# Weighted expert rows added into one row per token in memory, in a trunk layer with a grouped top-2 MoE

## The chip, the cores and the metric

One core of a Trainium2 chip. The metric is the device time of one execution in microseconds (us), lower is better.

## The reference, cut to what matters

Two inputs (512 sample tokens and 128 prompt tokens, width 1024) go through one trunk layer: an mLSTM scan, a Fourier mix, a residual with a layer norm, and then a mixture of 16 experts of which each token takes two. All is float32.

```python
def grouped_top2_moe(h, w_router, b_router, w_gate, w_up, w_down):
    probs = jax.nn.softmax((h @ w_router).astype(jnp.float32) + b_router, axis=-1)
    ...
    w = top_v / jnp.sum(top_v, axis=-1, keepdims=True)
    ...
    y = jnp.zeros_like(h)
    for e in range(N_EXPERTS):
        a = jax.nn.silu(h @ w_gate[e]) * (h @ w_up[e])
        y = y + combine[..., e:e + 1] * (a @ w_down[e])
    return y
...
    x = layer_norm(ALPHA * x + gate1 * (merged @ w_out), ln1_g, ln1_b)
    h2 = x * (1 + scale2) + shift2
    y2 = grouped_top2_moe(h2, w_router, b_router, w_gate, w_up, w_down)
    x = layer_norm(ALPHA * x + gate2 * y2, ln2_g, ln2_b)
```

## The kernel before

The 640 tokens are five tiles of 128. After the router, every (token, expert) pair gets a slot, the slots of an expert are padded to tiles of 128 rows, and a loop runs over the tiles in the order of the experts: GpSimd gathers the tile's 128 rows of `h2_d` by an indirect load, TensorE turns them and does gate, up and down in three products of high and low halves, ScalarE copies the result out of PSUM and stores the tile, unweighted, in its own rows of `y_d`. Each expert's 6 MB of weights are loaded by SyncE into one raw buffer each for gate, up and down, which come free when ScalarE and VectorE have split them. A tile's down product is done one step late, behind the next tile's gate and up. After the last tile, ten indirect loads fetch each token's two rows from `y_d`, TensorE combines them with diagonal matrices of the two weights, VectorE multiplies by the gate and adds the residual, ScalarE takes mean and variance, VectorE normalises, and SyncE stores.

Of the kernel before, what the change touches and what calls it, by code (L numbers as in the profile page):

```python
# [15 lines left out]
F32 = mybir.dt.float32  # L16
F32R = mybir.dt.float32r
I32 = mybir.dt.int32
# [43 lines left out]
def build(nc, a):  # L62
    ctx = ExitStack()
    with ctx:
# [3 lines left out]
        def pb(name):  # L68
            return ctx.enter_context(nc.psum_tensor(name, [P, 512], F32))
# [6 lines left out]
        h2_d = nc.dram_tensor("h2_d", (T, D), F32, kind="Internal").ap()  # L76

        y_d = nc.dram_tensor("y_d", ((SLOT_TILES + MAX_TILES) * P, D), F32, kind="Internal").ap()
# [100 lines left out]
        in_tile = r2[:, 3328:3588].rearrange("p (n j) -> p n j", j=ROW_TILES)  # L179
# [7 lines left out]
        NC = P + 2 * ROW_TILES + 2 * NT  # L187
# [3 lines left out]
        tok_f = const_f[:, P + 2 * ROW_TILES:NC]  # L191
# [16 lines left out]
        yg = [[zf[:, (2 * t + k) * 1024:(2 * t + k + 1) * 1024] for k in range(2)] for t in range(NT)]  # L208

        fin_w = r1[:, 0:2 * NT * P].rearrange("p (n q) -> p n q", q=P)  # L210
# [24 lines left out]
        slot_f, wtok, end_row = (late[:, 10 * n:10 * n + 10].rearrange("p (k t) -> p k t", k=2) for n in range(3))  # L235
        fin_mean, fin_sq, alpha_rstd = (late[:, 30 + NT * n:30 + NT * n + NT] for n in range(3))
        slot_i = late[:, 45:55].bitcast(I32)
        slot_tok = late[:, 56:56 + ROW_TILES].bitcast(I32)
        tok_cell = late[:, 82:83].bitcast(I32)
# [15 lines left out]
        bank = [pb(f"bank{n}") for n in range(8)]  # L255
# [127 lines left out]
        yg_loaded = [sem(f"yg_loaded{t}") for t in range(NT)]  # L383
        fin_diag = sem("fin_diag")
        fin_mm = sem("fin_mm")
        fin_scaled = sem("fin_scaled")
        fin_in = sem("fin_in")
# [23 lines left out]
        def _(sp):  # L411
# [47 lines left out]
            with sp.Fori(LATE_ADA // 2 + 1, N_ZB) as i:  # L459
# [3 lines left out]
            sp.dma_start(y_d[E * P:SLOT_TILES * P, :].rearrange("(p r) (c n) -> p (r c) n", p=P, n=P),  # L463
                         zeros[:, :].unsqueeze(1).to_broadcast([P, (SLOT_TILES - E) * KT, P])).then_inc(y_stored, 16)
# [58 lines left out]
            for tt in range(NT):  # L523
                if tt == NT - 1:

                    sp.wait_ge(o_mm, 2 * NT)
                    load_gate_up(0, which=(1,))
                    load_down(0)
                sp.wait_ge(h2_ready, 2 * tt + 2)
                sp.dma_start(h2_d[tt * P:(tt + 1) * P, :], h2[:, tt, :]).then_inc(h2_stored, 16)  # L530
# [8 lines left out]

            for tt in range(NL):  # L540
                sp.wait_ge(out_ready, tt + 1)
                sp.dma_start(a["y_sample"][0, tt * P:(tt + 1) * P, :], yg[tt][1]).then_inc(out_stored, 16)
            for n in range(2):
                half = slice(n * 512, (n + 1) * 512)
                sp.wait_ge(out_ready, NL + n + 1)
                sp.dma_start(a["y_prompt"][0, :, half], yg[NL][1][:, half]).then_inc(out_stored, 16)
# [7 lines left out]
        def _(pool):  # L554
# [46 lines left out]

            pool.wait_ge(hT_ready, KT)
# [19 lines left out]
            nc.gpsimd.iota(const_i[:, P + 2 * ROW_TILES:NC], pattern=[[0, 2], [P, NT]], base=0, channel_multiplier=1).then_inc(pool_chain, 1)  # L622
            chain[0] += 4
# [3 lines left out]
            pool.wait_ge(h2_stored, 16 * NT)  # L627
# [7 lines left out]

            nc.gpsimd.indirect_dma_start(hg, None, h2_d, bass.IndirectOffsetOnAxis(ap=slot_tok[:, 0:1], axis=0)).then_inc(hg_full, 16)
            last_one = last_of_all(pool)

            with pool.Fori(1, SLOT_TILES) as j:
                with pool.If(j < last_one + 1):  # L640
                    pool.wait_ge(hg_full, 16 * j)
                    pool.wait_ge(hg_turned, 2 * j)
                    gather(j)

            pool.wait_ge(y_stored, 16 * last_one + 48)
            pool.sem_inc(waited, 1)
            for tt in range(NT):
                for k in range(2):
                    nc.gpsimd.indirect_dma_start(yg[tt][k], None, y_d[0:SLOT_TILES * P, :], bass.IndirectOffsetOnAxis(ap=slot_i[:, k * NT + tt:k * NT + tt + 1], axis=0)).then_inc(yg_loaded[tt], 16)
# [3 lines left out]
        def _(act):  # L653
# [236 lines left out]
            def store_y(n):  # L890

                act.wait_ge(down_mm, n)
                act.wait_ge(y_stored, 16 * n)
                A(y_sb[:, 0:512], bank[5][:, :], ACT.Copy).then_inc(y_out, 1)
                A(y_sb[:, 512:D], bank[6][:, :], ACT.Copy).then_inc(y_out, 1)
                act.wait_ge(y_out, 2 * n)
                act.dma_start(y_d[bass.ds(P * n - P, P), :], y_sb).then_inc(y_stored, 16)
# [54 lines left out]
            rows_high(0)  # L952
            expert(0, 0, last, first=True)
# [5 lines left out]
            for n in range(2):  # L959
                act.wait_ge(end_out, n + 1)  # L960
                act.dma_start(y_d[bass.ds(P * last, P), n * 512:n * 512 + 512], y_end[:, n * 512:n * 512 + 512]).then_inc(y_stored, 16)
            for tt in range(NT):
                y = yg[tt][0]
                act.wait_ge(fin_in, tt + 1)
                then(A(fin_junk, y, ACT.Identity, scale=-1.0 / D, accum_out=fin_mean[:, tt:tt + 1]))
                then(A(fin_junk, y, ACT.Square, bias=fin_mean[:, tt:tt + 1], accum_out=fin_sq[:, tt:tt + 1]))
                A(rstd[:, tt:tt + 1], fin_sq[:, tt:tt + 1], ACT.Sqrt, scale=1.0 / D, bias=eps_col[:, 0:1]).then_inc(std_ready, 1)
# [3 lines left out]
        def _(pe):  # L971
# [435 lines left out]
            spin(18, 6)  # L1407
# [25 lines left out]
            pe.wait_ge(fin_diag, 2 * NT)  # L1433
            spin(44, 2)
            for tt in range(NT):
                pe.wait_ge(yg_loaded[tt], 32)
                if tt >= 2:
                    pe.wait_ge(fin_scaled, tt - 1)
                for n in range(2):
                    for k in range(2):  # L1440
                        last = MM(bank[2 * (tt % 2) + n][:, :], fin_w[:, k * NT + tt, :], yg[tt][k][:, n * 512:(n + 1) * 512], start=(k == 0), stop=(k == 1))
                    last.then_inc(fin_mm, 1)
# [3 lines left out]
        def _(dve):  # L1446
# [532 lines left out]
            then(V.tensor_copy(slot_i[:, :], slots))  # L1979
# [3 lines left out]
            V.tensor_copy(slot_tok[:, :], bank[7][:, 0:ROW_TILES]).then_inc(table_ready, 1)  # L1983
            split_low(g_hl, g_raw, g_hi, g_lo, 0, halves=(1,))
            split_low(u_hl, u_raw, u_hi, u_lo, 0, halves=(0,))
            for k, top in enumerate((0, 2)):
                then(V.tensor_tensor(rs[:, 8 + k, :], rs[:, top, :], rs[:, 7, :], ALU.mult))
                then(V.tensor_reduce(wtok[:, k, :], rs[:, 8 + k, :].rearrange("p (t g) -> p t g", g=EG), AX, ALU.add))  # L1988

# [60 lines left out]
            last = first_last(dve)  # L2050
            split_low(u_hl, u_raw, u_hi, u_lo, 0, halves=(1,))
            rows_low(0)
# [12 lines left out]
            for k in range(2):  # L2065
                for tt in range(NT):
                    V.tensor_scalar(fin_w[:, k * NT + tt, :], ident[:, :], wtok[:, k, tt:tt + 1], None, ALU.mult).then_inc(fin_diag, 1)
            for n in range(2):
                dve.wait_ge(down_mm, last + 1 + n)
                V.tensor_copy(y_end[:, n * 512:n * 512 + 512], bank[n][:, :]).then_inc(end_out, 1)  # L2070
            dve.wait_ge(rows2_loaded, 64)

            def combined(tt):

                c = 0 if tt < NL else 1
                y = yg[tt][0]
                for n in range(2):
                    half = slice(n * 512, (n + 1) * 512)
                    dve.wait_ge(fin_mm, 2 * tt + n + 1)
                    last = V.tensor_tensor(y[:, half], bank[2 * (tt % 2) + n][:, :], rows2[:, G2L + c, half], ALU.mult)  # L2080
                last.then_inc(fin_scaled, 1)
                dve.wait_ge(fin_scaled, tt + 1)
                V.tensor_tensor(y, y, xr[:, tt, :], ALU.add).then_inc(fin_in, 1)

            combined(0)
            for tt in range(NT):
                if tt + 1 < NT:
                    combined(tt + 1)
                y, out = yg[tt]
                dve.wait_ge(std_ready, FIN_SEEN + tt + 1)  # L2090
                then(V.reciprocal(rstd[:, tt:tt + 1], rstd[:, tt:tt + 1]))
                then(V.scalar_tensor_tensor(out=out, in0=y, scalar=fin_mean[:, tt:tt + 1], in1=rows2[:, LN2G, :], op0=ALU.add, op1=ALU.mult))
                for half in ((slice(0, D),) if tt < NT - 1 else (slice(0, 512), slice(512, D))):
                    V.scalar_tensor_tensor(out=out[:, half], in0=out[:, half], scalar=rstd[:, tt:tt + 1], in1=rows2[:, LN2B, half], op0=ALU.mult, op1=ALU.add).then_inc(out_ready, 1)
# [42 lines left out]
```

## Time and profile before

| what | before |
|---|---|
| time, median of 3 runs (lowest to highest) | 1140.11 us (1139.37 to 1140.6) |
| span of the profiled execution | 1142.2 us |
| busy: PE / PEld / DVE | 95% / 81% / 62% |
| busy: ACT / POOL | 42% / 8% |
| moved by DMA | 216.22 MB, mean 189 GB/s |

PE is TensorE's matmuls, PEld its weight loads, DVE VectorE, ACT ScalarE, POOL GpSimd and SP SyncE; a q behind an engine's name is its queue. Busy is the share of the span in which an engine has an instruction at work; an average over stages with different limits. The chain of waits is followed back from the last instruction, at each step to what released it.

### The profile page before, as it was taken

How to read it: one execution, taken by the hardware profiler on the slowest of the kernel's cores; microseconds unless marked ns; L12 is line 12 of the kernel's file. 1: busy time of each engine (PE TensorE's matmuls, PEld its weight loads, DVE VectorE, ACT ScalarE, POOL GpSimd, SP SyncE). 2: the span in 40 equal slices, each digit the busy share in tenths (PEclk: the TensorE clock that was granted, in tenths of full speed). 3: DMA queues.
4: the chain of work that ended last, by engine and by line, in shares of the span. 5: the costliest groups of instructions: out<-in, count | busy, mean ns of one | idle time of the engine just before them, and what ended most of it. 6: DMA issues, size and time to landing. Idle time of an engine off the chain costs nothing.

```text
span 1142.2 us, 15919 instructions
## 1 busy us (share of the span) xinstructions
PE 1086.4 (95%) x6040; PEld 926.4 (81%) x6041; DVE 711.9 (62%) x1022; ACT 476.3 (42%) x594; POOL 88.4 (8%) x106
## 2 busy tenths in 40 slices
PE   5999999999999999999899999989999999999994
PEld 1688989999999996666789988887888787788871
DVE  4899886411222114466766557588378889888838
ACT  1632121123243223322642120224468888888815
POOL 3000000000000000000002110010011112122030
PEclk8999999999999999999999999889999999999998
DMA  8755522212212262203440062433679999999864
GB/s 348 304 196 210 222 92 76 97 35 80 86 37 75 75 201 74 74 0 92 158 165 1 1 252 98 167 119 131 284 297 386 392 393 400 402 388 414 361 226 162
DMA packets 41345, 216.22 MB, mean 189 GB/s; under 512 B 3505, under 2 KB 18077, under 8 KB 29129
## 3 DMA queue, kind: packets, MB, share of 16 engines
q1 hardware_dynamic: 33529, 189.04, 43.2%
q0 software_dynamic: 4448, 14.88, 3.8%
q10 hardware_dynamic: 3316, 11.58, 2.6%
q8 instruction: 36, 0.59, 0.2%
q14 instruction: 16, 0.13, 0.0%
HBM read 193.94 MB, written 21.55 MB: 189 GB/s over the span
## 4 chain that ended last, share of the span: by engine, by line
PE 66%; DVE 13%; DMA 11%; ACT 5%; issue 3%; SPq 0%; ACTq 0%; DVEq 0%; POOL 0%; POOLq 0%
PE bank L984 18%; PE bank L985 18%; PE bank L986 18%; DMA z<-w_gate_rows 9%; PE bank L1134 2%; DVE g_hl L1891 2%; ACT g_hl L853 2%; PE bank L975 2%; DVE z L1478 1%; PE bank L1044 1%; PE bank L1153 1%; DVE r L1710 1%; PE bank L1301 1%; DVE r L1707 1%; ACT r L789 1%
## 5 line engine op out<-in xcount | busy, mean ns | idle before, releaser
L984 PE MATMUL bank<-hT_hi,w_hl 128*128 128x320 f32 x704 | 218.5, 310 | 0.0
L985 PE MATMUL bank<-hT_lo,w_hl 128*128 128x320 f32 x704 | 217.5, 309 | 0.0
L986 PE MATMUL bank<-hT_hi,w_hl 128*128 128x320 f32 x704 | 217.5, 309 | 0.0
L1461 DVE TENSOR_TENSOR w_hl<-r,w_hl 128x1024 fp32r<-128x1024 f32 x52 | 63.2, 1222 | 139.2 <-ACT w_hl L672 139.2
L984 PEld LDWEIGHTS bank<-hT_hi,w_hl 128*128 128x128 f32 x704 | 132.1, 188 | 6.2 <-issue 6.0
L985 PEld LDWEIGHTS bank<-hT_lo,w_hl 128*128 128x128 f32 x704 | 132.2, 188 | 0.0
L986 PEld LDWEIGHTS bank<-hT_hi,w_hl 128*128 128x128 f32 x704 | 132.2, 188 | 0.0
L672 ACT ACTIVATE w_hl<-r 128x1024 fp32r<-128x1024 f32 x52 | 54.2, 1052 | 93.5 <-PE bank L986 93.5
L1891 DVE TENSOR_TENSOR g_hl<-z,g_hl 128x2048 fp32r<-128x2048 f32 x32 | 72.0, 2288 | 25.6 <-ACT g_hl L853 25.6
L1891 DVE TENSOR_TENSOR d_hl<-z,d_hl 128x2048 fp32r<-128x2048 f32 x30 | 67.4, 2289 | 16.5 <-ACT d_hl L853 16.5
L1552 DVE SCALAR_TENSOR_TENSOR z<-z,cond 128x512 f32<-128x512 f32 x112 | 75.4, 738 | 0.0
L1891 DVE TENSOR_TENSOR u_hl<-z,u_hl 128x2048 fp32r<-128x2048 f32 x32 | 71.8, 2284 | 1.2 <-DVE a_col L1988 1.0
L709 ACT ACTIVATE z<-bank,cols 128x320 f32 (+1 forms) x44 | 23.3, 529 | 101.3 <-PE bank L986 101.2
L853 ACT ACTIVATE u_hl<-z 128x2048 fp32r<-128x2048 f32 x32 | 59.5, 1911 | 12.0 <-DMA z<-w_up_rows 12.0
L853 ACT ACTIVATE g_hl<-z 128x2048 fp32r<-128x2048 f32 x32 | 59.6, 1910 | 10.3 <-DMA z<-w_gate_rows 10.3
L984 PE MATMUL bank<-g_hl,hgT_hl 128*128 128x512 f32 x144 | 57.5, 400 | 4.7 <-DVE hgT_hl L1993 3.6
L853 ACT ACTIVATE d_hl<-z 128x2048 fp32r<-128x2048 f32 x30 | 55.8, 1909 | 9.0 <-DMA z<-w_down_rows 6.4
L984 PE MATMUL bank<-u_hl,hgT_hl 128*128 128x512 f32 x144 | 57.6, 400 | 0.0
L986 PE MATMUL bank<-g_hl,hgT_hl 128*128 128x512 f32 x144 | 57.0, 396 | 0.0
L985 PE MATMUL bank<-g_hl,hgT_hl 128*128 128x512 f32 x144 | 56.7, 394 | 0.0
L986 PE MATMUL bank<-u_hl,hgT_hl 128*128 128x512 f32 x144 | 56.3, 391 | 0.0
L985 PE MATMUL bank<-u_hl,hgT_hl 128*128 128x512 f32 x144 | 56.2, 390 | 0.0
(365 smaller groups left out, 2254.2 us busy)
## 6 DMA issues: line engine op xcount, KB each, us to landing
z<-w_gate_rows SPq DMA_DIRECT2D x16, 2048.0 KB, 11.6
z<-w_up_rows SPq DMA_DIRECT2D x16, 2048.0 KB, 11.2
z<-w_down_rows SPq DMA_DIRECT2D x16, 2048.0 KB, 11.1
r<-w_in_blocks SPq DMA_DIRECT2D x26, 1024.0 KB, 4.7
z<-w_ada_blocks SPq DMA_DIRECT2D x8, 2048.0 KB, 8.7
y_d<-r ACTq DMA_DIRECT2D x17, 512.0 KB, 11.3
y_d<-zeros SPq DMA_DIRECT2D x1, 4608.0 KB, 19.5
r<-w_ada_blocks SPq DMA_DIRECT2D x4, 1024.0 KB, 8.3
```

Source lines behind the costliest of these rows:

```text
L672: A(w[:, f % 2, 0], raw[f // 2][:, :, (f % 2) * P:(f % 2 + 1) * P], ACT.Copy).then_inc(w_hi, 1)
L709: first_half = A(z[:, bass.ds(4 * b + f, 1), 0:TH].rearrange("p a t -> p (a t)"), bank[2 * (f % 2)][:, 0:TH], ACT.Sigmoid if gate else ACT ...
L789: last = A(v, v, ACT.Identity, scale=rstd4[:, tt, h:h + 1], bias=mv4[:, tt, h, 1:2])
L853: A(hl[:, 0, b * n:(b + 1) * n], w[:, b * 2048:(b + 1) * 2048].rearrange("p (k n) -> p k n", k=n), ACT.Copy).then_inc(hi, 1)
L975: return nc.tensor.transpose(out, in_, ident[0:rows, 0:rows])
L984: MM(dst, sta(0), mov(0), start=start, stop=False)
L985: MM(dst, sta(0), mov(1), start=False, stop=False)
L986: return MM(dst, sta(1), mov(0), start=False, stop=stop)
L1134: last = MM(bank[s][:, :], z[:, ZK + 2 * h + b, s * P:(s + 1) * P], z[:, ZQ + 2 * h + b, 0:TL], start=(b == 0), stop=(b == 1))
L1461: V.tensor_tensor(w[:, f % 2, 1], raw[f // 2][:, :, (f % 2) * P:(f % 2 + 1) * P], w[:, f % 2, 0].bitcast(F32), ALU.subtract).then_inc(w_lo, 1)
L1552: V.scalar_tensor_tensor(out=acc, in0=ada_ring[s][:, k, :], scalar=col, in1=acc, op0=ALU.mult, op1=ALU.add).then_inc(ada_dve, 1)
L1891: V.tensor_tensor(hl[:, 1, b * n:(b + 1) * n], w[:, b * 2048:(b + 1) * 2048].rearrange("p (k n) -> p k n", k=n), hl[:, 0, b * n:(b + 1) * ...
```

## The change

Slot weights get their own table: ten small matmuls give `slot_w`, a weight for every row of every tile, and ScalarE multiplies by it while it copies a tile out of PSUM (VectorE does it for the last tile). The tile is no longer stored in rows of its own: GpSimd issues an indirect store with addition, which adds the 128 rows to the rows of their tokens in `y_acc`, zeroed early in the kernel. Padding rows point at 128 spare rows, each at its own, in `h2_d` (zeros) and in `y_acc`; before they all pointed at token 0. Additions wait for one another, and GpSimd issues the gather of tile m+3 ahead of the addition of tile m. In the tail five plain loads on SyncE's queue take the place of the ten indirect ones, and VectorE multiplies what they bring by the gate. TensorE adds the residual and that product in PSUM with the identity, in pairs of banks that ScalarE and VectorE then read; matmuls that only kept TensorE at work ahead of the tail are gone, and one square root is moved ahead of the norm. Some of the splits of expert 0's weights move behind the weight table and the first rows.

```diff
         def pb(name):
-            return ctx.enter_context(nc.psum_tensor(name, [P, 512], F32))
+            return ctx.enter_context(nc.psum_tensor(name, [P, 1024], F32))
...
         mod_d = nc.dram_tensor("mod_d", (2, 6 * D), F32, kind="Internal").ap()
-        h2_d = nc.dram_tensor("h2_d", (T, D), F32, kind="Internal").ap()
-
-        y_d = nc.dram_tensor("y_d", ((SLOT_TILES + MAX_TILES) * P, D), F32, kind="Internal").ap()
+        h2_d = nc.dram_tensor("h2_d", (P + T, D), F32, kind="Internal").ap()
+
+        y_acc = nc.dram_tensor("y_acc", (P + T, D), F32, kind="Internal").ap()
...
         G2L, G2C, LN2G, LN2B = range(4)
-        yg = [[zf[:, (2 * t + k) * 1024:(2 * t + k + 1) * 1024] for k in range(2)] for t in range(NT)]
-
-        fin_w = r1[:, 0:2 * NT * P].rearrange("p (n q) -> p n q", q=P)
+        yt = [zf[:, 2 * t * 1024:(2 * t + 1) * 1024] for t in range(NT)]
+        out = [zf[:, (2 * t + 1) * 1024:(2 * t + 2) * 1024] for t in range(NT)]
         fin_junk = zf[:, 10240:11264]
...
         late = a_col[:, :, :].rearrange("p t g -> p (t g)")
-        slot_f, wtok, end_row = (late[:, 10 * n:10 * n + 10].rearrange("p (k t) -> p k t", k=2) for n in range(3))
+        slot_f, wtok = (late[:, 10 * n:10 * n + 10].rearrange("p (k t) -> p k t", k=2) for n in range(2))
         fin_mean, fin_sq, alpha_rstd = (late[:, 30 + NT * n:30 + NT * n + NT] for n in range(3))
-        slot_i = late[:, 45:55].bitcast(I32)
-        slot_tok = late[:, 56:56 + ROW_TILES].bitcast(I32)
-        tok_cell = late[:, 82:83].bitcast(I32)
+        slot_tok = late[:, 50:80].bitcast(I32)
+        tok_cell, add_cell = (late[:, 82 + n:83 + n].bitcast(I32) for n in range(2))
+        slot_w = late[:, 84:116]
         em_col = sb("em_col", [P, NT, GR])
...
-        bank = [pb(f"bank{n}") for n in range(8)]
+        two_banks = [pb(f"bank{n}") for n in range(4)]
+        bank = [two_banks[n // 2][:, n % 2 * 512:n % 2 * 512 + 512] for n in range(8)]
...
             sp.wait_ge(pool_setup, 3)
-            sp.dma_start(y_d[E * P:SLOT_TILES * P, :].rearrange("(p r) (c n) -> p (r c) n", p=P, n=P),
-                         zeros[:, :].unsqueeze(1).to_broadcast([P, (SLOT_TILES - E) * KT, P])).then_inc(y_stored, 16)
+            sp.dma_start(y_acc[P:P + T, :].rearrange("(p r) (c n) -> p (r c) n", p=P, n=P),
+                         zeros[:, :].unsqueeze(1).to_broadcast([P, NT * KT, P])).then_inc(h2_stored, 16)
+            sp.dma_start(h2_d[0:P, :].rearrange("p (c n) -> p c n", n=P), zeros[:, :].unsqueeze(1).to_broadcast([P, KT, P])).then_inc(h2_stored, 16)
             sp.wait_ge(w_used, NZ)
...
                 sp.wait_ge(h2_ready, 2 * tt + 2)
-                sp.dma_start(h2_d[tt * P:(tt + 1) * P, :], h2[:, tt, :]).then_inc(h2_stored, 16)
+                sp.dma_start(h2_d[P + tt * P:P + (tt + 1) * P, :], h2[:, tt, :]).then_inc(h2_stored, 16)
...
+            sp.wait_ge(all_added, 1)
+            for tt in range(NT):
+                sp.dma_start(yt[tt], y_acc[P + tt * P:P + (tt + 1) * P, :]).then_inc(yt_loaded[tt], 16)
             for tt in range(NL):
                 sp.wait_ge(out_ready, tt + 1)
-                sp.dma_start(a["y_sample"][0, tt * P:(tt + 1) * P, :], yg[tt][1]).then_inc(out_stored, 16)
+                sp.dma_start(a["y_sample"][0, tt * P:(tt + 1) * P, :], out[tt]).then_inc(out_stored, 16)
             for n in range(2):
...
                 sp.wait_ge(out_ready, NL + n + 1)
-                sp.dma_start(a["y_prompt"][0, :, half], yg[NL][1][:, half]).then_inc(out_stored, 16)
+                sp.dma_start(a["y_prompt"][0, :, half], out[NL][:, half]).then_inc(out_stored, 16)
             sp.wait_ge(out_stored, 16 * (NT + 1))
...
+            pool.wait_ge(pool_setup, 3)
+            nc.gpsimd.dma_start(y_acc[0:P, :].rearrange("p (c n) -> p c n", n=P), zeros[:, :].unsqueeze(1).to_broadcast([P, KT, P])).then_inc(y_stored, 16)
             pool.wait_ge(hT_ready, KT)
...
             nc.gpsimd.iota(const_i[:, P + ROW_TILES:P + 2 * ROW_TILES], pattern=[[1, ROW_TILES]], base=1, channel_multiplier=0).then_inc(pool_chain, 1)
-            nc.gpsimd.iota(const_i[:, P + 2 * ROW_TILES:NC], pattern=[[0, 2], [P, NT]], base=0, channel_multiplier=1).then_inc(pool_chain, 1)
-            chain[0] += 4
+            nc.gpsimd.iota(const_i[:, P + 2 * ROW_TILES:NC - 1], pattern=[[0, 2], [P, NT]], base=P, channel_multiplier=1).then_inc(pool_chain, 1)
+            nc.gpsimd.iota(const_i[:, NC - 1:NC], pattern=[[0, 1]], base=0, channel_multiplier=1).then_inc(pool_chain, 1)
+            chain[0] += 5
             pool.wait_ge(pool_chain, chain[0])
...
             pool.wait_ge(table_ready, 1)
-            pool.wait_ge(h2_stored, 16 * NT)
+            pool.wait_ge(h2_stored, 16 * (NT + 2))
             pool.wait_ge(o_mm, 2 * NT)
...
+            def next_rows(j):
+                pool.wait_ge(hg_full, 16 * j)
+                pool.wait_ge(hg_turned, 2 * j)
+                gather(j)
+
+            def add_rows(m, end=False):
+                pool.wait_ge(y_stored, 16 * m + 16)
+                nc.gpsimd.tensor_copy(add_cell[:, :], slot_tok[:, bass.ds(m, 1)]).then_inc(add_cell_ready, 1)
+                pool.wait_ge(add_cell_ready, m + 1)
+                if end:
+                    pool.wait_ge(end_out, 2)
+                else:
+                    pool.wait_ge(y_out, 2 * m + 2)
+                pool.sem_inc(waited, 1)
+                nc.gpsimd.indirect_dma_start(y_acc, bass.IndirectOffsetOnAxis(ap=add_cell[:, :], axis=0), y_end if end else y_sb, None,
+                                             compute_op=ALU.add).then_inc(y_stored, 16)
+
             nc.gpsimd.indirect_dma_start(hg, None, h2_d, bass.IndirectOffsetOnAxis(ap=slot_tok[:, 0:1], axis=0)).then_inc(hg_full, 16)
...
-            with pool.Fori(1, SLOT_TILES) as j:
-                with pool.If(j < last_one + 1):
-                    pool.wait_ge(hg_full, 16 * j)
-                    pool.wait_ge(hg_turned, 2 * j)
-                    gather(j)
-
-            pool.wait_ge(y_stored, 16 * last_one + 48)
-            pool.sem_inc(waited, 1)
-            for tt in range(NT):
-                for k in range(2):
-                    nc.gpsimd.indirect_dma_start(yg[tt][k], None, y_d[0:SLOT_TILES * P, :], bass.IndirectOffsetOnAxis(ap=slot_i[:, k * NT + tt:k * NT + tt + 1], axis=0)).then_inc(yg_loaded[tt], 16)
+            for j in range(1, 3):
+                next_rows(j)
+            with pool.Fori(0, SLOT_TILES - 1) as m:
+                with pool.If(m < last_one):
+                    with pool.If(m + 2 < last_one):
+                        next_rows(m + 3)
+                    add_rows(m)
+            add_rows(last_one, end=True)
+            pool.wait_ge(y_stored, 16 * last_one + 32)
+            pool.sem_inc(all_added, 1)
...
                 act.wait_ge(y_stored, 16 * n)
-                A(y_sb[:, 0:512], bank[5][:, :], ACT.Copy).then_inc(y_out, 1)
-                A(y_sb[:, 512:D], bank[6][:, :], ACT.Copy).then_inc(y_out, 1)
-                act.wait_ge(y_out, 2 * n)
-                act.dma_start(y_d[bass.ds(P * n - P, P), :], y_sb).then_inc(y_stored, 16)
+                weight = slot_w[:, bass.ds(n - 1, 1)]
+                A(y_sb[:, 0:512], bank[5][:, :], ACT.Copy, scale=weight).then_inc(y_out, 1)
+                A(y_sb[:, 512:D], bank[6][:, :], ACT.Copy, scale=weight).then_inc(y_out, 1)
...
             rows_high(0)
+            act.wait_ge(slot_w_mm, 1)
+            then(A(slot_w[:, 0:ROW_TILES], bank[6][:, 0:ROW_TILES], ACT.Copy))
             expert(0, 0, last, first=True)
...
             expert(E - 1, lo, last)
-            for n in range(2):
-                act.wait_ge(end_out, n + 1)
-                act.dma_start(y_d[bass.ds(P * last, P), n * 512:n * 512 + 512], y_end[:, n * 512:n * 512 + 512]).then_inc(y_stored, 16)
+            A(fin_sq[:, 0:1], eps_col[:, 0:1], ACT.Sqrt).then_inc(std_ready, 1)
+            act.wait_ge(std_ready, FIN_SEEN + 1)
             for tt in range(NT):
-                y = yg[tt][0]
-                act.wait_ge(fin_in, tt + 1)
+                y = two_banks[(tt + 1) % 4][:, :]
+                act.wait_ge(fin_mm, tt + 1)
                 then(A(fin_junk, y, ACT.Identity, scale=-1.0 / D, accum_out=fin_mean[:, tt:tt + 1]))
...
             last = first_last(pe)
-            spin(18, 6)
+            pe.wait_ge(routing_in, 3)
+            for n in range(2 * NT):
+                last_w = MM(bank[6][:, 0:ROW_TILES], in_row_r[:, n, :].bitcast(F32), in_tile_w[:, n, :], start=(n == 0), stop=(n == 2 * NT - 1))
+            last_w.then_inc(slot_w_mm, 1)
+            spin(10, 5)
             turn_rows(0)
...
                 down(last + 1, E - 1, end=True)
-            pe.wait_ge(fin_diag, 2 * NT)
-            spin(44, 2)
+            pe.wait_ge(x1_ready, NT)
+
+            def residual(tt):
+                for n in range(2):
+                    MM(two_banks[(tt + 1) % 4][:, n * 512:n * 512 + 512], ident[:, :], xr[:, tt, n * 512:n * 512 + 512], start=True, stop=False)
+
+            residual(0)
+            pe.wait_ge(std_ready, FIN_SEEN + 1)
+            residual(1)
+            residual(2)
+            pe.wait_ge(end_out, 2)
+            residual(3)
             for tt in range(NT):
-                pe.wait_ge(yg_loaded[tt], 32)
-                if tt >= 2:
-                    pe.wait_ge(fin_scaled, tt - 1)
+                if tt == NT - 1:
+                    pe.wait_ge(fin_read, 1)
+                    residual(tt)
+                pe.wait_ge(fin_scaled, tt + 1)
                 for n in range(2):
-                    for k in range(2):
-                        last = MM(bank[2 * (tt % 2) + n][:, :], fin_w[:, k * NT + tt, :], yg[tt][k][:, n * 512:(n + 1) * 512], start=(k == 0), stop=(k == 1))
-                    last.then_inc(fin_mm, 1)
+                    last = MM(two_banks[(tt + 1) % 4][:, n * 512:n * 512 + 512], ident[:, :], yt[tt][:, n * 512:n * 512 + 512], start=False, stop=True)
+                last.then_inc(fin_mm, 1)
...
             dve.wait_ge(dve_chain, chain[0])
-            then(V.tensor_copy(slot_i[:, :], slots))
             then(V.reciprocal(rs[:, 7, :], rs[:, 4, :]))
...
             dve.wait_ge(routing_mm, 2)
-            V.tensor_copy(slot_tok[:, :], bank[7][:, 0:ROW_TILES]).then_inc(table_ready, 1)
-            split_low(g_hl, g_raw, g_hi, g_lo, 0, halves=(1,))
-            split_low(u_hl, u_raw, u_hi, u_lo, 0, halves=(0,))
+            V.tensor_scalar(slot_tok[:, 0:ROW_TILES], bank[7][:, 0:ROW_TILES], own_row, None, ALU.max).then_inc(table_ready, 1)
             for k, top in enumerate((0, 2)):
...
                 then(V.tensor_reduce(wtok[:, k, :], rs[:, 8 + k, :].rearrange("p (t g) -> p t g", g=EG), AX, ALU.add))
+            V.tensor_tensor(in_tile_w, in_tile, along(wtok[:, :, :].rearrange("p k t -> p (k t)"), ROW_TILES), ALU.mult).then_inc(routing_in, 1)
+            split_low(g_hl, g_raw, g_hi, g_lo, 0, halves=(1,))
+            split_low(u_hl, u_raw, u_hi, u_lo, 0, halves=(0,))
...
             last = first_last(dve)
+            rows_low(0)
             split_low(u_hl, u_raw, u_hi, u_lo, 0, halves=(1,))
-            rows_low(0)
             dve.wait_ge(ln1b_scaled, 1)
...
             expert(E - 1, lo, last)
-            for k in range(2):
-                for tt in range(NT):
-                    V.tensor_scalar(fin_w[:, k * NT + tt, :], ident[:, :], wtok[:, k, tt:tt + 1], None, ALU.mult).then_inc(fin_diag, 1)
             for n in range(2):
                 dve.wait_ge(down_mm, last + 1 + n)
-                V.tensor_copy(y_end[:, n * 512:n * 512 + 512], bank[n][:, :]).then_inc(end_out, 1)
+                V.tensor_tensor(y_end[:, n * 512:n * 512 + 512], bank[n][:, :], slot_w[:, bass.ds(last, 1)].to_broadcast([P, 512]), ALU.mult).then_inc(end_out, 1)
             dve.wait_ge(rows2_loaded, 64)
-
-            def combined(tt):
-
-                c = 0 if tt < NL else 1
-                y = yg[tt][0]
-                for n in range(2):
-                    half = slice(n * 512, (n + 1) * 512)
-                    dve.wait_ge(fin_mm, 2 * tt + n + 1)
-                    last = V.tensor_tensor(y[:, half], bank[2 * (tt % 2) + n][:, :], rows2[:, G2L + c, half], ALU.mult)
-                last.then_inc(fin_scaled, 1)
-                dve.wait_ge(fin_scaled, tt + 1)
-                V.tensor_tensor(y, y, xr[:, tt, :], ALU.add).then_inc(fin_in, 1)
-
-            combined(0)
             for tt in range(NT):
-                if tt + 1 < NT:
-                    combined(tt + 1)
-                y, out = yg[tt]
-                dve.wait_ge(std_ready, FIN_SEEN + tt + 1)
+                dve.wait_ge(yt_loaded[tt], 32)
+                V.tensor_tensor(yt[tt], yt[tt], rows2[:, G2L if tt < NL else G2C, :], ALU.mult).then_inc(fin_scaled, 1)
+            for tt in range(NT):
+                dve.wait_ge(std_ready, FIN_SEEN + tt + 2)
                 then(V.reciprocal(rstd[:, tt:tt + 1], rstd[:, tt:tt + 1]))
-                then(V.scalar_tensor_tensor(out=out, in0=y, scalar=fin_mean[:, tt:tt + 1], in1=rows2[:, LN2G, :], op0=ALU.add, op1=ALU.mult))
+                V.scalar_tensor_tensor(out=out[tt], in0=two_banks[(tt + 1) % 4][:, :], scalar=fin_mean[:, tt:tt + 1], in1=rows2[:, LN2G, :], op0=ALU.add, op1=ALU.mult).then_inc(fin_read, 1)
+                dve.wait_ge(fin_read, tt + 1)
                 for half in ((slice(0, D),) if tt < NT - 1 else (slice(0, 512), slice(512, D))):
-                    V.scalar_tensor_tensor(out=out[:, half], in0=out[:, half], scalar=rstd[:, tt:tt + 1], in1=rows2[:, LN2B, half], op0=ALU.mult, op1=ALU.add).then_inc(out_ready, 1)
+                    V.scalar_tensor_tensor(out=out[tt][:, half], in0=out[tt][:, half], scalar=rstd[:, tt:tt + 1], in1=rows2[:, LN2B, half], op0=ALU.mult, op1=ALU.add).then_inc(out_ready, 1)
...
 _INS = ["x_prompt", "x_sample", "state_C", "state_n", "state_m", "c", "c_ctx", "w_in", "b_in", "w_a", "w_b", "w_out",
```

## Rows read from the trace of the kernel before

**Rows 1.** The chain of waits, middle of the MoE loop: start us, us, what
```profile
870.90 11.89 DMA z<-w_gate_rows
...
1019.06 11.48 DMA z<-w_gate_rows
```
**Rows 2.** Stretch late in the loop: us, busy us by engine, TensorE clock, DMA share, GB/s
```profile
1040.00:1080.00 40.00, 40.00 (x191) 33.03 (x191) 35.62 (x23) 34.70 (x30) 3.88 (x2) 1.00 1.01 410
```
**Rows 3.** The chain of waits, the tail
```profile
1103.10 5.49 DMA z<-y_d,a_col
...
1126.40 1.21 DVE z L2080 x2
...
1131.57 1.21 DVE z L2080 x2
...
1134.06 1.16 ACT z L965 x2
1135.24 1.25 ACT z L966 x2
```

More of the change, by code:

```diff
@@ L178, in build @@
         tile_ge = r2[:, 1664:1924].rearrange("p (n j) -> p n j", j=ROW_TILES)
-        in_tile = r2[:, 3328:3588].rearrange("p (n j) -> p n j", j=ROW_TILES)
+        in_tile = r2[:, 3712:3972].rearrange("p (n j) -> p n j", j=ROW_TILES)
+        in_tile_w = r2[:, 1024:1284].rearrange("p (n j) -> p n j", j=ROW_TILES)
         in_row_r = at("in_row_r", [P, 2 * NT, P], R2_AT + 4 * 2048)
@@ L185, in build @@
         tile_f, row_f = r2[:, 3600:3610], r2[:, 3616:3626]
-        NC = P + 2 * ROW_TILES + 2 * NT
+        NC = P + 2 * ROW_TILES + 2 * NT + 1
         const_i = zf[:, 22528:22528 + NC].bitcast(I32)
@@ L190, in build @@
         row_less, tile_first, tile_next = const_f[:, 0:P], const_f[:, P:P + ROW_TILES], const_f[:, P + ROW_TILES:P + 2 * ROW_TILES]
-        tok_f = const_f[:, P + 2 * ROW_TILES:NC]
+        tok_f, own_row = const_f[:, P + 2 * ROW_TILES:NC - 1], const_f[:, NC - 1:NC]
         g_hl = at("g_hl", [P, 2, KT, DE], Z_AT)
@@ L382, in build @@
         end_out = sem("end_out")
-        yg_loaded = [sem(f"yg_loaded{t}") for t in range(NT)]
-        fin_diag = sem("fin_diag")
+        yt_loaded = [*ada_first_full, ada_end_full[0]]
+        slot_w_mm = sem("slot_w_mm")
+        add_cell_ready = sem("add_cell_ready")
+        all_added = sem("all_added")
         fin_mm = sem("fin_mm")
         fin_scaled = sem("fin_scaled")
-        fin_in = sem("fin_in")
+        fin_read = sem("fin_read")
         out_ready = sem("out_ready")
```

## The prediction

> The change acts in two places, with opposite signs.
>
> In the tail VectorE sets the pace: the chain of waits passes the gate multiplication of successive token tiles at 1126.40 and 1131.57, 5.17 us apart [rows 3]. The change gives the residual to TensorE, so the longest work per tile becomes ScalarE's two passes, 1.16 + 1.25 us, with the square root and gaps about 2.9 us. Over four further tiles that is 4 x 2.3 = 9 us less. The first tile reaches ScalarE about 2 us sooner, for lack of an addition and of a table load. The way there hardly shortens: the old first rows landed at 1103.10 + 5.49 = 1108.6 [rows 3], and the last addition must wait for the one before it, land, and release the plain loads. Tail: 11 us less.
>
> In the MoE loop the chain hangs on the gate weights: from 870.90 to 1019.06 it shows nine of their loads, one in 18.5 us [rows 1]. One expert with one tile moves 6.3 MB of weights and 0.52 MB each of gather and store, 7.34 MB, or 396 GB/s; the best stretch shows 410 with the DMA engines wholly busy [rows 2]. An addition must also read what it adds to. With 0.52 MB more, 7.86 MB at 410 GB/s take 19.2 us, 0.7 us more per cycle; over nine cycles 6 to 7 us are given back, as TensorE has no more than half a microsecond of slack per tile to hide them. The weight table and the new order ahead of the loop cost about nothing.
>
> The sum is 11 - 7 = 4 us less: 1136 us.
>
> The strongest way to the other side: additions cost the queues far more than a plain store and hold up the gathers that share GpSimd's queue, so each of the nine cycles grows by over 2 us, and the kernel ends at 1149 us.
>
> I predict 1136 us, 1125 to 1151; faster 0.58, within 0.2% 0.12, slower 0.30.

## The result, and the profile after

| what | before | after |
|---|---|---|
| time, median (lowest to highest), 20 runs each | 1140.66 us (1136.71 to 1147.0) | 1146.35 us (1141.39 to 1152.13) |
| ratio, 95% interval | | 1.0044 [1.0031, 1.0057] |
| span of the profiled execution | 1142.2 us | 1145.4 us |
| busy: PE / PEld / DVE | 95% / 81% / 62% | 95% / 80% / 62% |
| busy: ACT / POOL | 42% / 8% | 42% / 11% |
| moved by DMA | 216.22 MB | 212.53 MB |

The change makes the kernel slower by 0.44%, 5 to 6 us. A ledger by landmarks of the two traces says where (each difference is the start of the later landmark less that of the earlier one; the slot table is its copy by VectorE, a product is VectorE's gate times up of one tile, of which there are 18):

| stretch | before | after | difference |
|---|---|---|---|
| start to the slot table | 758.36 | 761.33 | +2.97 |
| slot table to the first product | 22.54 | 28.10 | +5.56 |
| first to last product (the loop) | 304.81 | 305.08 | +0.27 |
| last product to the end of the last copy from PSUM | 13.11 | 13.13 | +0.02 |
| from there to ScalarE's first pass of the norm | 15.54 | 18.79 | +3.25 |
| from there to the end of the span | 27.84 | 18.97 | -8.87 |
| sum | 1142.2 | 1145.4 | +3.20 |

The lines that answer to [rows 1]: the chain of waits in the middle of the loop of the kernel after (start us, us, what). Up to 959.70 it passes through the up weights, whose loads come (959.70 - 885.94) / 4 = 18.4 us apart, hardly other than before. From 977.64 on it passes through six additions, (1069.33 - 977.64) / 5 = 18.3 us apart: ScalarE waits until one has landed before it writes the next tile into the same buffer.

```profile
885.94 12.01 DMA z<-w_up_rows
...
959.70 12.16 DMA z<-w_up_rows
...
977.64 13.34 DMA y_acc<-r,a_col
...
1069.33 13.36 DMA y_acc<-r,a_col
```

To [rows 2], the same window of the kernel after (stretch, length, busy us of PE, PEld, DVE, ACT and POOL, clock, DMA share, GB/s). In the row of before TensorE is busy for all of the 40.00 us; here it is for 39.23, and the last column has 394 in place of 410:

```profile
1040.00:1080.00 40.00, 39.23 (x184) 31.92 (x183) 34.81 (x22) 34.02 (x30) 13.68 (x8) 1.00 1.02 394
```

To [rows 3], the chain of the tail of the kernel after. Two additions land one after the other, 6.2 us each, then the plain loads; after that VectorE's tiles come 2.7 us apart, where [rows 3] has 5.17. The window shows the four first matmuls behind the loads at a granted clock of 0.50; TensorE had been idle for 8.77 us ahead of them. Four like them at a clock of 1.00, at 1133.56, take 1.88 us.

```profile
1103.75 6.22 DMA y_acc<-r,a_col
1110.39 0.51 issue
1111.13 6.10 DMA y_acc<-r,a_col
1117.30 3.87 DMA z<-y_acc
1121.27 1.24 DVE z L2111
1122.54 3.80 PE bank L1481 x4
1126.43 1.12 ACT z L991 x2
...
1129.34 1.29 DVE z L2115
...
1132.05 1.29 DVE z L2115
```

```profile
1122.50:1126.40 3.90, 3.86 (x5) 1.79 (x6) 3.81 (x4) 0.00 (x0) 0.00 (x0) 0.50 0.73 299
```

The largest loss is ahead of the loop. The timeline of the kernel before, from the slot table to the first product (start us, us, engine, line; in brackets idle time and what ended it). SyncE's load of the next gate weights (SPq) waits for the first gathered rows, so it starts when they are there or later; TensorE turns them (L975) 0.15 us later.

```profile
764.62 2.29 DVE L1891 TENSOR_TENSOR u_hl<-z,u_hl 128x2048 fp32r<-128x2048 f32 x1 [0.96 <-DVE a_col L1988]
765.04 0.33 SPq L514 DMA_DIRECT2D z<-w_gate_rows  x1
765.19 1.04 PE L975 MATMUL bank<-ident,z 128*128 128x128 f32 x8
...
780.90 0.69 DVE L1998 TENSOR_TENSOR r<-r,bank 128x512 f32<-128x512 f32 x1 [0.20 <-DVE r L2057]
```

The same of the kernel after. The rows are there by 766.27, but TensorE is in the weight table (L1435) and then in its filling matmuls (L1361) and turns them only at 771.51. The split of u (DVE L1931 at 774.36) now runs behind the rows and not while they are awaited.

```profile
762.81 4.47 PE L1435 MATMUL bank<-r,in_row_r 128*128 128x26 f32 x20 [1.59 <-DVE r L2026]
...
766.27 0.33 SPq L518 DMA_DIRECT2D z<-w_gate_rows  x1
...
767.10 4.62 PE L1361 MATMUL bank<-ones,before 128*128 128x128 f32 x20
...
771.51 1.42 PE L1001 MATMUL bank<-ident,z 128*128 128x128 f32 x8
...
774.36 2.28 DVE L1931 TENSOR_TENSOR u_hl<-z,u_hl 128x2048 fp32r<-128x2048 f32 x1
...
789.43 0.69 DVE L2038 TENSOR_TENSOR r<-r,bank 128x512 f32<-128x512 f32 x1 [0.20 <-DVE r L2097]
```

Windows of the kernel after over the table, the filling matmuls (which only keep TensorE at work) and the first 12 matmuls of tile 1 (columns as above): the granted clock is 0.50 in all three, the lower level, 1.2 GHz.

```profile
762.80:767.10 4.30, 4.29 (x21) 4.29 (x21) 4.30 (x2) 0.00 (x0) 0.12 (x1) 0.50 0.41 122
767.10:771.50 4.40, 4.40 (x21) 4.40 (x22) 0.06 (x1) 0.00 (x0) 0.00 (x0) 0.50 0.96 343
790.70:796.10 5.40, 5.33 (x13) 4.17 (x14) 5.01 (x4) 0.00 (x0) 0.00 (x0) 0.50 0.10 42
```

In the kernel before the clock falls in the same place, behind 1.20 us of idle time, but what runs at 0.50 there is filling matmuls while the rows are still on their way, and the clock is up again before they are turned:

```profile
759.45:762.80 3.35, 3.35 (x15) 3.35 (x16) 3.35 (x2) 0.00 (x0) 2.19 (x1) 0.50 0.19 27
762.80:765.20 2.40, 2.40 (x23) 2.40 (x23) 1.34 (x6) 0.00 (x0) 0.00 (x0) 0.98 0.48 181
```

### The profile page after: what moved, and what is told of

Read it like the earlier page. It is cut to its first block, busy times and chain, and to the rows that moved or that the text cites. A ratio compares the mean times of both kernels' runs of the same rounds, so it can differ in the third digit from the quotient of the medians.

```text
span 1145.4 us, 15824 instructions
## 1 busy us (share of the span) xinstructions
PE 1083.7 (95%) x5956; PEld 921.8 (80%) x5957; DVE 705.6 (62%) x1002; ACT 476.4 (42%) x595; POOL 127.0 (11%) x134
## 2 busy tenths in 40 slices
DMA packets 37568, 212.53 MB, mean 186 GB/s; under 512 B 3442, under 2 KB 14942, under 8 KB 25354
## 4 chain that ended last, share of the span: by engine, by line
PE 65%; DMA 15%; DVE 11%; ACT 5%; issue 3%; SPq 1%; DVEq 0%; POOLq 0%; ACTq 0%; POOL 0%
PE bank L1010 17%; PE bank L1012 16%; PE bank L1011 16%; DMA y_acc<-r,a_col 8%; DMA z<-w_up_rows 5%; PE bank L1160 2%; DVE u_hl L1931 2%; ACT u_hl L879 2%; DMA z<-x_cols 2%; PE bank L1001 2%; PE bank L1179 1%; PE bank L1070 1%; PE bank L1327 1%; PE bank L1181 1%; DVE r L1750 1%
## 5 line engine op out<-in xcount | busy, mean ns | idle before, releaser
L1931 DVE TENSOR_TENSOR g_hl<-z,g_hl 128x2048 fp32r<-128x2048 f32 x32 | 72.0, 2288 | 14.0 <-ACT g_hl L879 14.0
L1931 DVE TENSOR_TENSOR d_hl<-z,d_hl 128x2048 fp32r<-128x2048 f32 x30 | 67.4, 2288 | 18.1 <-ACT d_hl L879 18.1
L1931 DVE TENSOR_TENSOR u_hl<-z,u_hl 128x2048 fp32r<-128x2048 f32 x32 | 72.0, 2287 | 9.7 <-ACT u_hl L879 9.5
L625 POOL TENSOR_TENSOR z<-z 128x640 f32<-128x640 f32 x8 | 15.6, 1950 | 442.7 <-DVE z L1881 442.7
L1010 PE MATMUL bank<-u_hl,hgT_hl 128*128 128x512 f32 x144 | 57.8, 402 | 0.0
L1012 PE MATMUL bank<-u_hl,hgT_hl 128*128 128x512 f32 x144 | 56.4, 391 | 0.0
```

The costliest lines, as they stand in the source:

```text
L625: nc.gpsimd.tensor_tensor(z[:, ZGA + m, :], z[:, ZGA + m, :], z[:, ZGB + m, :], ALU.add).then_inc(merged, 1)
L1010: MM(dst, sta(0), mov(0), start=start, stop=False)
L1012: return MM(dst, sta(1), mov(0), start=False, stop=stop)
L1931: V.tensor_tensor(hl[:, 1, b * n:(b + 1) * n], w[:, b * 2048:(b + 1) * 2048].rearrange("p (k n) -> p k n", k=n), hl[:, 0, b * n:(b + 1) * ...
```

## The experiments

The theory after the two traces: the loss is ahead of the loop, 5.6 us in the new order there and perhaps 3 us in the first 50 us; the additions cost the loop nothing. Its rival: the additions do cost the loop what the prediction said, and the late start hides it. Ratios are to the kernel before, run on the same chip.

### The old order ahead of the loop

```diff
+            spin(18, 6)
+            turn_rows(0)
+            project(bank[0], g_hl, g_lo, 0, rows=0).then_inc(gate_mm, 1)
             pe.wait_ge(routing_in, 3)
...
-            spin(10, 5)
-            turn_rows(0)
-            project(bank[0], g_hl, g_lo, 0, rows=0).then_inc(gate_mm, 1)
...
+            split_low(g_hl, g_raw, g_hi, g_lo, 0, halves=(1,))
+            split_low(u_hl, u_raw, u_hi, u_lo, 0, halves=(0,))
...
-            split_low(g_hl, g_raw, g_hi, g_lo, 0, halves=(1,))
-            split_low(u_hl, u_raw, u_hi, u_lo, 0, halves=(0,))
...
-            rows_low(0)
             split_low(u_hl, u_raw, u_hi, u_lo, 0, halves=(1,))
+            rows_low(0)
```

> The changed kernel, with the work between the router and the MoE loop put back in the old order: the second half of u is split ahead of the first rows, the splits run ahead of the weight table, the ten table matmuls run behind the gate projection of tile 0, and TensorE keeps busy until the first rows land as in the kernel before. The additions and the tail stay as changed. Theory: the time was lost there, 5.5 us from the slot table to the first product of gate and up (22.5 us in the trace of before, 28.1 us in that of the change), and the loop itself costs the same (304.8 and 305.1 us from the first to the last product); so the first product should come 22 to 23.5 us behind the slot table, the loop should stay at 304 to 306 us, and the kernel at about 1140.5 us, ratio 0.9985 to 1.001. Rival: the additions load the DMA queues by 0.5 MB more per tile, the late start of the loop only hid that, and with an early start the loop takes 309 to 312 us; the ratio stays at 1.003 to 1.005.

Measured: 1140.52 us, ratio 0.9979 [0.996, 0.9997]. The timeline of this kernel shows the rows turned 0.12 us after the load that waits for them, the table (L1438) in 2.31 us behind the gate projection, and the first product 781.04 - 758.17 = 22.87 us behind the slot table:

```profile
764.95 0.33 SPq L518 DMA_DIRECT2D z<-w_gate_rows  x1
...
765.07 1.04 PE L1001 MATMUL bank<-ident,z 128*128 128x128 f32 x8
...
773.03 2.31 PE L1438 MATMUL bank<-r,in_row_r 128*128 128x26 f32 x20
...
781.04 0.69 DVE L2038 TENSOR_TENSOR r<-r,bank 128x512 f32<-128x512 f32 x1 [0.47 <-PE bank L1012]
```

The loop takes 305.39 us. So undoing the new order takes back the whole of the loss: the kernel is faster than before, and 0.65% (7 us) below the change. The rival's 309 to 312 us do not come.

### Half of that order

```diff
-            rows_low(0)
             split_low(u_hl, u_raw, u_hi, u_lo, 0, halves=(1,))
+            rows_low(0)
```

> The changed kernel with one of its moves ahead of the loop undone: the second half of u is split ahead of the first rows again, so that it runs while the rows are still on their way; the weight table and TensorE's filling matmuls stay where the change put them. With all of the old order the first product came 22.9 us behind the slot table, with the changed order 26.9 to 28.1. Theory: each of the two parts has about half of it, so here 24.5 to 26 us, and the kernel 2 to 3 us less than the changed one (ratio about 1.002). Rivals: the split alone has all of it (23 us), or none, the table's place has all (27 to 28 us).

Measured: first product 24.64 us behind the slot table, loop 305.29 us; 1140.93 us, ratio 1.0011 [0.9993, 1.0029]. The split behind the rows has about half; the rest is the table and the filling matmuls in front of the rows. How much the whole order costs differs between executions: three other kernels of this study with the changed order have the first product 26.84 to 26.85 us behind the slot table, where the changed kernel's trace has 28.10. So of the 4 to 5 us above the 22.87 us of the old order, 2.2 to 3.5 go with the split.

### The zeros of the spare rows, later

```diff
-            pool.wait_ge(pool_setup, 3)
-            nc.gpsimd.dma_start(y_acc[0:P, :].rearrange("p (c n) -> p c n", n=P), zeros[:, :].unsqueeze(1).to_broadcast([P, KT, P])).then_inc(y_stored, 16)
             pool.wait_ge(hT_ready, KT)
...
             pool.wait_ge(mod_ready, N_ADA + 1)
+            pool.wait_ge(pool_setup, 3)
+            nc.gpsimd.dma_start(y_acc[0:P, :].rearrange("p (c n) -> p c n", n=P), zeros[:, :].unsqueeze(1).to_broadcast([P, KT, P])).then_inc(y_stored, 16)
```

> The changed kernel, with the zeros for the 128 spare rows of y_acc stored after x, the first weights and the router's weights have landed (about 50 us) and not at 11.6 us among them. Theory: that 512 KB store takes its share of DMA engines that are wholly busy, and x and the first weights land later; in the changed kernel's trace the first matmul of the gate columns starts at 45.5 us and in the one before at 41.8 us. It should start at 42 to 43.5 us here, and the kernel should take 2 to 3 us less than the changed one, about 1144 us (ratio to the kernel before about 1.002). Rival: the first 50 us differ from one execution to the next by as much anyway, and the ratio stays at 1.0044, with the first gate matmul at 45 us or scattered.

Measured: the first gate matmul at 45.22 us, no earlier; 1144.73 us, ratio 1.0028 [1.0006, 1.005], which overlaps that of the change. Over the nine traces of this study that matmul starts at 44.3 to 46.4 us in the four kernels with the early store and at 41.8 to 45.2 us in the five without it; the slot table, where the loss would have to arrive, comes at 758.2 to 761.3 and at 757.4 to 763.9 us. Only x itself shows the store: its two loads take 22.9 to 23.2 us (median) in the four kernels with the early store and 21.4 to 21.6 us in the five without. If that reaches the slot table, it is less than executions differ by; this part of the theory is not borne out.

### Both

> Both edits together: the zeros of the spare rows stored after the first loads, and the old order between router and loop. Theory: the two delays ahead of the loop are the whole of the loss and add up to about 8 us, and what is left of the change is the shorter tail; about 1138 us, ratio 0.996 to 0.999, the first product at 780 to 782 us as in the kernel before. Rival (the loop pays for the additions): ratio 1.001 or more, with the loop from first to last product above 308 us.

Measured: 1139.01 us, ratio 0.9976 [0.9955, 0.9996], no other than with the old order alone; first product at 781.81 us, loop 305.78 us. That product is 24.46 us behind the slot table, later than the 22.87 us of the old order alone. In this trace the filling matmuls ran at a clock of 1.00, and the clock was at 0.50 from 768 to 770 us, in the gate projection. So the old order does not give the same stretch each time either.

### Stores that do not add

```diff
-                nc.gpsimd.indirect_dma_start(y_acc, bass.IndirectOffsetOnAxis(ap=add_cell[:, :], axis=0), y_end if end else y_sb, None,
-                                             compute_op=ALU.add).then_inc(y_stored, 16)
+                nc.gpsimd.indirect_dma_start(y_acc, bass.IndirectOffsetOnAxis(ap=add_cell[:, :], axis=0), y_end if end else y_sb, None).then_inc(y_stored, 16)
```

> The changed kernel with indirect stores that do not add: each tile's rows overwrite those of their tokens, so the second expert's share replaces the first's and the sum over experts is left out. Everything else, all order and all waits, is as changed. It prices the addition itself. Theory: the loop is not bound by what the additions move, so from the first to the last product it still takes 303 to 306 us; only the two stores at the end land sooner (6.2 us from issue each now, about 4.5 then), so 2 to 4 us less in all. Rival of the prediction: the reading half of the additions costs 0.7 us per cycle over nine cycles or more, and the loop shrinks by 6 us or more, the kernel by 8 or more.

Measured: 1136.04 us, ratio 0.9944 [0.992, 0.9968], 1.0% below the change. The loop takes 300.84 us. Its steady part, from the third product to the seventeenth, is read from VectorE's timeline; first the kernel after (258.04 us for 14 steps), then the one with plain stores (251.43 us; most of its steps take 17.73 us):

```profile
823.32 0.69 DVE L2038 TENSOR_TENSOR r<-r,bank 128x512 f32<-128x512 f32 x1 [4.19 <-PE bank L1012]
...
1081.36 0.68 DVE L2038 TENSOR_TENSOR r<-r,bank 128x512 f32<-128x512 f32 x1
```

```profile
821.50 0.69 DVE L2037 TENSOR_TENSOR r<-r,bank 128x512 f32<-128x512 f32 x1 [4.19 <-PE bank L1011]
...
1072.93 0.68 DVE L2037 TENSOR_TENSOR r<-r,bank 128x512 f32<-128x512 f32 x1
```

The last step is longer with plain stores, 15.47 us against 13.15, so the whole loop gains 4.2 us and not 6.6. From 880 to 1030 us the kernel before, the one after and the one with plain stores show these windows; with plain stores TensorE is busy throughout:

```profile
880.00:1030.00 150.00, 146.32 (x690) 120.49 (x689) 128.85 (x83) 126.15 (x107) 27.11 (x16) 1.00 1.00 397
880.00:1030.00 150.00, 148.83 (x699) 122.25 (x698) 129.81 (x84) 127.08 (x106) 50.37 (x34) 1.00 1.02 399
880.00:1030.00 150.00, 150.00 (x712) 124.66 (x711) 133.39 (x84) 131.63 (x110) 48.13 (x34) 1.00 1.00 412
```

The chain of its tail has one store instead of two, and that lands in 3.30 us:

```profile
1102.29 3.30 DMA y_acc<-r,a_col
1105.66 3.53 DMA z<-y_acc
...
1113.39 1.12 ACT z L990 x2
```

GpSimd's queue from 880 to 1030 us (packets, MB, share of 16 engines), after and with plain stores: 2.49% per MB against 1.63%, with about half of the bytes in additions. The measure also moves with the load: the queue of the kernel before, with gathers alone, takes 8.7% for 4.28 MB, 2.03% per MB.

```profile
q0 software_dynamic: 2309, 8.39, 20.9%
```

```profile
q0 software_dynamic: 2446, 8.91, 14.5%
```

So the theory that additions cost the loop nothing falls: they cost 6.6 us of its 14 steady steps, of which 4.2 us are left over the whole loop, and 6.9 us more from the last copy to the first pass of the norm (18.79 us, and here 1113.39 - 1101.51 = 11.88). Yet the kernel before, with plain stores, needs 258.59 us for the same 14 steps. Something else in the change pays that back.

### What pays it back: padding rows, and the way of the stores

First the kernel before, with padding rows gathered from rows of their own:

```diff
+            sp.dma_start(h2_d[0:P, :].rearrange("p (c n) -> p c n", n=P), zeros[:, :].unsqueeze(1).to_broadcast([P, KT, P])).then_inc(h2_stored, 16)
...
-                sp.dma_start(h2_d[tt * P:(tt + 1) * P, :], h2[:, tt, :]).then_inc(h2_stored, 16)
+                sp.dma_start(h2_d[P + tt * P:P + (tt + 1) * P, :], h2[:, tt, :]).then_inc(h2_stored, 16)
...
-            V.tensor_copy(slot_tok[:, :], bank[7][:, 0:ROW_TILES]).then_inc(table_ready, 1)
+            V.tensor_scalar(slot_tok[:, :], bank[7][:, 0:ROW_TILES], own_row, None, ALU.max).then_inc(table_ready, 1)
```

> The kernel before with one part of the change alone: padding rows of a tile are gathered from 128 zero rows of their own, not all from token 0's row; stores, combination and tail stay as before. With stores that do not add, the changed kernel ran the middle of its loop at 17.73 us a tile, against 18.5 in the kernel before, which stores as many bytes; something else in the change pays 4 us of the loop. Theory: gathering many padding rows from one address is slow (the gather landed in 13.5 us in the kernel before and in 9.9 with plain stores), so here the gather lands in 10 to 12 us, the loop from first to last product takes 300 to 303 us in place of 304.8, and the kernel 2 to 5 us less than before (ratio 0.996 to 0.998). Rival: it is the stores' move from ScalarE's queue to GpSimd's, and here the loop stays at 304 to 306 us and the ratio at 0.999 to 1.001.

Measured: 1141.98 us, ratio 1.001 [0.9986, 1.0034]; loop 300.55 us, the 14 steps 255.52 us; the gather lands in 13.3 us (median), hardly sooner than the 13.5 us before, so that repeated reads of one row are slow is not borne out. The loop is shorter in this trace, the time is not.

Then the changed kernel with plain stores on ScalarE's queue:

```diff
                 A(y_sb[:, 512:D], bank[6][:, :], ACT.Copy, scale=weight).then_inc(y_out, 1)
+                act.wait_ge(y_out, 2 * n)
+                act.dma_start(y_acc[bass.ds(P * n, P), :], y_sb).then_inc(y_stored, 16)
...
-                    add_rows(m)
```

> The changed kernel with the tiles stored whole and plain through ScalarE's own queue, as in the kernel before, each in rows of its own; the last tile is still stored by GpSimd, without addition, and the tail reads rows that hold no sum, so the sum over experts is left out. Against the run with plain indirect stores on GpSimd's queue only the way of the stores differs: the bytes and all else are the same. Theory: the way of the stores is what pays, and here the loop from first to last product takes 304 to 306 us, its middle 18.3 to 18.6 us a tile, as in the kernel before. Rival: it is something else in the change (no store to issue and wait for is not it, as padding rows are not), and the loop stays at 300 to 302 us, 17.7 to 17.9 us a tile.

Measured: 1136.26 us, ratio 0.9959 [0.9934, 0.9984]; loop 302.18 us, the 14 steps 255.15 us, some at 17.7 and some at 18.3 us. It lies between what the two theories wanted. More than the queue differs from the run with plain stores on GpSimd's queue: these stores are direct, to rows in sequence, and not indirect, and SyncE stores the zeros of the spare rows.

| kernel | 14 steady steps |
|---|---|
| before | 258.59 us |
| before, padding rows spread | 255.52 us |
| changed, plain stores on ScalarE's queue | 255.15 us |
| changed, plain stores on GpSimd's queue | 251.43 us |
| five kernels with additions (the change, and with parts undone) | 258.04 to 260.84 us |

In these traces about 3 us go with the padding rows and about 4 us with the way of the stores. One execution stands behind each row, and kernels with the same loop differ by up to 2.8 us, so the halves are not settled; the sum, 7.2 us, is beyond that spread.

## Why the prediction was wrong

It forecast 1136 us, 4 us faster; measured were 1146.35 us against 1140.66 us, slower by a ratio of 1.0044 [1.0031, 1.0057]. The main cause is the new order of work between the router and the MoE loop, which the prediction put at nothing in half a sentence and without a reason. With the old order put back and nothing else, the kernel took 1140.52 us, ratio 0.9979 [0.996, 0.9997].

**"The weight table and the new order ahead of the loop cost about nothing": this step failed.** From the slot table (which token's row goes where in the tiles) to the first product of gate and up the kernel before takes 22.54 us and the changed one 28.10 us, 5.56 us more. In three other runs with the changed order it was 26.8 us, so the traces show 4.3 to 5.6 us.

One part is TensorE's. It takes its work in the order of the program, and the change puts the ten matmuls of the weight table and ten filling matmuls, which only keep it at work, between the gather's issue and the turning of the gathered rows. The rows were in SBUF at 766.27 us at the latest, and were turned at 771.51 us, 5.2 us later (0.15 us in the kernel before). Both stretches ran at a granted clock of 0.50, that is at 1.2 GHz: ahead of them TensorE had run ten small matmuls and then been idle for 1.59 us, waiting for the weights' columns. In the kernel before the clock fell to 0.50 too, behind 1.20 us of idle time, but only filling matmuls ran at it, while the rows were awaited. At 0.50 the table takes 4.47 us; put behind the gate projection, at 1.00, it took 2.31 us. In another run 18 filling matmuls at 1.00 took 4.28 us, so the ten here would take about 2.4 us; by this estimate some 4 of the 5.2 us are the clock's. The Trainium skill ("TensorE: Matmul & The Clock Gate", "What's actually happening") has these two levels and a clock that falls after idle time. The traces agree with the levels; a fall right behind this idle time shows in the two traces compared here, but in one other run, with the old order and the spare rows' zeros stored later, 1.27 us of idle in the same place left the clock at 1.00.

The other part is VectorE's. It used to split half of the up weights (2.28 us) while the rows were on their way; behind the rows that split pushes back VectorE's ten residual instructions and with them the first product. With the old order put back, the first product came after 22.87 us. Undoing only the place of the split gave 24.64 us and a ratio of 1.0011 [0.9993, 1.0029]. Both parts count.

**"In the loop 6 to 7 us are given back": the size was near, the sum was not.** With indirect stores that do not add (the sum over experts is then left out), 14 steady steps of the loop take 251.43 us, against 258.04 us with additions. That is 6.6 us, but the agreement is partly luck. The forecast had nine cycles of 0.7 us, and measured were 14 steps of 0.47 us; the last step gave 2.3 us back, so the whole loop gained 4.2 us. Nor was 410 GB/s shown to be a ceiling: TensorE was busy for all of the 40.00 us of that row, and with plain stores the kernel moved 412 GB/s for 150 us, again with TensorE busy throughout.

That an addition must read what it adds to is also what the Trainium skill says of the adds in collectives, which need two source reads ("Collectives: The Full Stack", "The bandwidth ceiling: the fold count and why AG ≠ RS ≠ AR"). Here the share of DMA time that GpSimd's queue takes per MB rises from 1.63% to 2.49% with half of its bytes added, but gathers alone had 2.03% in the kernel before, so this does not price the reading by itself. Additions also wait for one another, and in the changed kernel's trace the chain of waits passes through six of them, 18.3 us apart. In the four other kernels with additions it passes through loads of weights at much the same pace. Which of the two, the reading or the waiting, costs the 0.47 us a step was not told apart.

But the first to the last product took 305.08 us after the change and 304.81 us before, so the loss is not seen: other parts of the change make the loop cheaper by about the same amount. What the prediction left out is that the kernel before was also slowed by something the change removes. Its 14 steps took 258.59 us with plain stores of as many bytes. Two candidates were tried. Padding rows gathered from rows of their own, in the kernel before, gave 255.52 us; direct stores by ScalarE's queue in place of indirect ones by GpSimd's, in the changed kernel without additions, gave 255.15 us against 251.43. In single traces they are worth 3 and 4 us, but the first alone did not shorten the time (1.001 [0.9986, 1.0034]), and the second was not told apart in time. This stays open.

The other way that the prediction named, additions that hold up the gathers and make each cycle over 2 us longer, did not come: the gathers landed in 11.9 us (median), against 13.5 us before. That its 1149 us lies close to the measured time is chance.

**"Tail: 11 us less": half of it.** The size of the pace was right: from ScalarE's first pass to the end of the span 27.84 us became 18.97, 8.9 us less, where 9 were forecast. Not ScalarE's two passes set it, as forecast, but still VectorE, whose tiles come 2.7 us apart. The part on the way there was wrong: the first tile was to reach ScalarE 2 us sooner, and it came 3.25 us later. The last addition waits until the one before has landed, and each takes 6.2 us on quiet queues; the plain loads then take 3.9 us, and the four first matmuls 3.8 us. These ran at a granted clock of 0.50 behind 8.77 us of idle time; four like them took 1.88 us at 1.00. In the kernel before filling matmuls stood ahead of the tail, and the clock there was 1.00; the change took them out. A plain indirect store lands in 3.3 us in the same place, and with plain stores throughout, the way from the last copy to the first pass takes 11.9 us in place of 18.8, 1.1 us of it in those matmuls. By these traces the additions cost the tail 6.9 us, more than the 4.2 us that they cost the loop from end to end.

The sum was to be 11 - 7 = 4 us less. By the traces it is -5.6 in the tail, +0.3 in the loop and +5.6 ahead of it. The 3 us that are left of the difference of the two spans lie ahead of the slot table, which comes anywhere from 757.4 to 763.9 us in the nine traces; storing the spare rows' zeros later did not bring it forward.

## What to carry to other kernels

Work put between a transfer's issue and its first use is free only if it ends before the transfer does: look for the engine that takes it in order, and at which clock it will run there. Price an adding store by a run with plain stores, and where additions must wait for one another count two of their landings at the end, not one. When a priced loss does not show in the sum, look for what else the change took away before calling the price wrong.

## What the runs showed of the hardware that was not expected

- An adding indirect store of 512 KB landed in 6.1 to 6.2 us on quiet queues, a plain one in 3.3 us. GpSimd's own time for the issue rose too, from 0.97 to 1.57 us in the tail.
- The DMA engines shown wholly busy were not at their limit: from 880 to 1030 us the kernel before moved 397 GB/s at a DMA share of 1.00, and the changed kernel with plain stores on GpSimd's queue 412 GB/s at the same share, with most tiles 17.73 us apart in place of 18.5 (one trace each). A share of 1.00 did not mean that no more fits in.
- TensorE's clock fell to 0.50 behind idle times as short as 1.20 and 1.59 us between small matmuls, and another trace with 1.27 us in the same place stayed at 1.00 there. The same order of work took 26.8 to 28.1 us in four traces.
